# Attention inside a streaming layer: the division by the softmax sum is moved into the turning of the probabilities

## The chip, the cores and the metric

The kernel runs on one core of a Trainium2 chip. The metric is device time in microseconds. The kernel before takes 2365.14 us, the median of three runs (2364.72 to 2367.22).

## The reference, cut to what matters

One inference step of a hybrid layer over 1024 new prompt frames and 32 sample frames that continue a cached stream of 256. A normalised input is projected once; some columns feed a gated recurrence (8 heads), some feed latent attention (8 heads). Both results are gated, joined, projected by w_out and added to the input; a last normalisation follows. The change lies in the attention:

```python
s = (jnp.einsum('bqhr,bkr->bhqk', ql, c_kv)
     + jnp.einsum('bqhd,bkd->bhqk', qr, k_rope)).astype(jnp.float32) * scale
s = jnp.where(visible[None, None], s, -jnp.inf)
p = jax.nn.softmax(s, axis=-1).astype(c_kv.dtype)
return jnp.einsum('bhqk,bkr->bqhr', p, c_kv)
...
o_m = jnp.einsum('bthr,rhv->bthv', o_lat, w_uv).reshape(b, t, MLA_WIDTH) * jax.nn.silu(z_m)
```

All data are float32. Queries see keys block by block of 64 frames.

## The kernel before, in words

The program is a row of stages, each with its own block of instruction streams: `project` (the large input projection, more than half of the time), `recur`, `latents`, `attend`, and `project_out`. A stage begins when every engine has ended the one before.

`attend` goes through four pairs of heads. For each pair TensorE computes queries, keys and values (`chunk`, L1984, and L2098), then `attention` runs for the even head and for the odd one. Keys and values are laid out per head, and queries and keys are split into a high and a low part for products in float32r.

Within `attention(h)` there are nine query tiles: eight of 128 prompt queries and one of the 32 sample queries. A prompt tile t sees t + 1 key blocks of 128; the tiles come in the order 7, 0, 6, 1, 5, 2, 4, 3, so their widths are 1024, 128, 896, 256, 768, 384, 640 and 512 columns, 36 blocks in all. The sample's tile has 288 columns in 3 blocks. The loop has 12 steps `st`, numbered through all heads as `g = 9 h + st`, and is a software pipeline written out by hand. In step st:

- TensorE computes the scores of tile st (L2020, L2023), marked S{g}. In the same step it turns the probabilities of tile st - 2 (L2035), block by block of 128 keys, into the PSUM tiles `ptp`, marked T{g-2}_0 for the first four blocks and T{g-2}_1 for the rest; and it multiplies the values with the turned probabilities of tile st - 3 (L2054) into `oT`, marked O{g-3}. In steps 9 to 11 it also computes keys or rope queries that come later, except in the last head.
- VectorE masks the hidden corner of the scores of tile st (L1898) and takes the row maximum (L1900, max{g}). For tile st - 1 it takes the reciprocal of the row sums (L1905, inv{g-1}) and multiplies the probabilities by it in place (L1907, norm{g-1}). In odd steps the maximum comes first, in even steps the division. It copies the second half of the turned tile out of PSUM (L1926) and multiplies tile st - 3 of the result by the gate (L1936, mix{g-3}).
- ScalarE copies the first half of the turned tile (L1807) and computes the exponentials of tile st with their row sums (L1819, E{g}).

`probs` holds three tiles, `pT` two. At each head's beginning TensorE has nothing to turn until the first tile went through maximum, exponential and division.

All order across engines is by three counters, one per engine (`DVE`, `ACTS`, `PE`), whose values have names: `DVE.at("norm5")` is the count at which that instruction is done. `attention_names` lists the names in each engine's order.

GpSimd has one task in this stage (L1744 to L1750), for the last head alone: seven parts (`EARLY`) of the first w_out tile and of the joined result are split into high and low for `project_out`. Each part is a cast (L1748) and a subtraction (L1750). It waits for the transfers of these data, which SyncE issues after the last query chunk (L1735 to L1740), and for nothing of head 7. Its keys 5 to 11 only choose the semaphore to wait for; GpSimd takes the parts one after the other.

Of the kernel before, what the change touches and what calls it, by code (L numbers as in the profile page):

```python
# [10 lines left out]
P = 128  # L11
# [4 lines left out]
T = SEQ + DEC  # L16
EPS = 1e-6
HEADS = 8
# [870 lines left out]
class Marks:  # L889
# [8 lines left out]
    def done(self, instruction, name):  # L898
        assert self.names[self.next] == name, (name, self.names[self.next])
        self.next += 1  # L900
        instruction.then_inc(self.sem, 1)
# [635 lines left out]
def attend(nc, a, d, cols, ident, out, late):  # L1537


    with ExitStack() as ctx:  # L1540
        s = Space(nc, ctx, "mla")
        at, parts = 0, []
# [12 lines left out]
        NT = TOKEN_TILES  # L1555
# [15 lines left out]
        probs = s.sb("probs", [P, 3, SEQ])  # L1571
        pT = s.sb("pT", [P, 2, SEQ])
        gate, mix = (s.sb(n, [P, 2, T]) for n in ("gate", "mix"))
        nm, total, inv = (s.sb(n, [P, 3]) for n in ("nm", "total", "inv"))
        big = [s.ps(f"big{u}", [P, 1024]) for u in range(2)]
        small = s.ps("small", [P, 512])
        ptp = [s.ps(f"ptp{g}", [P, 512]) for g in range(2)]
# [5 lines left out]
        TILE = [(P * t, P, list(range(t + 1))) for t in ORDER] + [(SEQ, DEC, list(range(PROMPT_TILES, len(KEY_TILES))))]  # L1583
# [7 lines left out]
        def groups(x):  # L1591

            at, parts = 0, []
            for b in TILE[x][2]:
                parts.append((b, at, KEY_TILES[b][1]))
                at += KEY_TILES[b][1]
            return [parts[j:j + 4] for j in range(0, len(parts), 4)], at
# [38 lines left out]
        def attention_names(h):  # L1636
            i, e = divmod(h, 2)
            for st in range(NT + 3):
                g = NT * h + st
                for n in ("act", "dve"):  # L1640
                    if e == 0 and st in (4, 6):
                        names[n].append(f"w_{'k1' if st == 4 else 'q1'}_{i}")
                    if e == 1 and i + 1 < PAIRS and st in (4, 5, 6):
                        names[n].append(f"w_{('qr', 'q0', 'v')[st - 4]}_{i + 1}")
                if st < NT:
                    names["pe"].append(f"S{g}")
                if 0 <= st - 2 < NT:
                    two = len(groups(st - 2)[0]) > 1
                    names["pe"] += [f"T{g - 2}_0"] + [f"T{g - 2}_1"] * two
                    names["act"].append(f"T{g - 2}_0")  # L1650
                if st < NT:
                    names["act"].append(f"E{g}")
                if st >= NT:
                    if e == 0:
                        for n in ("pe", "act"):
                            names[n].append(f"k1{i}_{st - NT}")
                    elif i + 1 < PAIRS:
                        for n in ("pe", "act"):
                            names[n].append(f"qr{i + 1}_{st - NT}")
                top = [f"max{g}"] if st < NT else []  # L1660
                norm = [f"inv{g - 1}", f"norm{g - 1}"] if 0 <= st - 1 < NT else []
                names["dve"] += top + norm if st % 2 else norm + top
                if 0 <= st - 2 < NT and len(groups(st - 2)[0]) > 1:
                    names["dve"].append(f"T{g - 2}_1")
                if st >= NT and e == 0:
                    names["dve"].append(f"k1{i}_{st - NT}")
                if 0 <= st - 3 < NT:
                    names["pe"].append(f"O{g - 3}")
                    names["dve"].append(f"mix{g - 3}")
            if e == 0:  # L1670
                for n in ("pe", "act", "dve"):
                    names[n] += [f"k1{i}_{KCH - 1}"] + [f"q1{i}_{c}" for c in Q_CHUNKS]
# [11 lines left out]

        ring_in, v_in = [s.sem(f"ring_in{x}") for x in range(3)], s.sem("v_in")
        gate_in, mix_out = ([s.sem(f"{n}{e}") for e in range(2)] for n in ("gate_in", "mix_out"))
        masked = s.sem("masked")
        dup_in = [s.sem(f"dup_in{x}") for x in range(4)]
        block = ctx.enter_context(nc.Block())
        q_up = a["w_q_up"][0].rearrange("(k p) h n -> p k h n", p=P)  # L1690
# [50 lines left out]

        @block.gpsimd
        def _(pool):
            for n, (st, (raw_part, hi, lo)) in enumerate(EARLY.items()):  # L1744
                pool.wait_ge(w0_in if st < 7 else mix0_in[int(st > 8)], 16)
                if st == 11:
                    pool.wait_ge(DVE.sem, DVE.at(f"mix{NT * (HEADS - 1) - 1}"))
                pool.tensor_copy(hi, raw_part).then_inc(early_hi, 1)  # L1748
                pool.wait_ge(early_hi, n + 1)
                pool.tensor_tensor(lo, raw_part, hi.bitcast(F32), ALU.subtract).then_inc(early_lo, 1)  # L1750

        def ring_count(n):

# [111 lines left out]
        def _(dve):  # L1865
# [24 lines left out]
            def attention(h):  # L1890
                i, e = divmod(h, 2)

                def top(st):
                    g, n, width, u = NT * h + st, TILE[st][1], groups(st)[1], (NT * h + st) % 3
                    pe(f"S{g}")
                    if st < PROMPT_TILES:

                        dve.memset(SLOT[st][0:CHUNK, width - CHUNK:width], HIDDEN).then_inc(masked, 1)  # L1898
                        dve.wait_ge(masked, PROMPT_TILES * h + st + 1)
                    done(dve.tensor_reduce(nm[0:n, u:u + 1], SLOT[st][0:n, 0:width], AX.X, ALU.max, negate=True), f"max{g}")  # L1900

                def norm(st):
                    g, n, width, u = NT * h + st, TILE[st][1], groups(st)[1], (NT * h + st) % 3
                    act(f"E{g}")
                    done(dve.reciprocal(inv[0:n, u:u + 1], total[0:n, u:u + 1]), f"inv{g}")  # L1905
                    own(f"inv{g}")
                    done(dve.tensor_scalar(probs[0:n, u, 0:width], probs[0:n, u, 0:width], inv[0:n, u:u + 1], None, ALU.mult), f"norm{g}")  # L1907

                for st in range(NT + 3):
                    g = NT * h + st  # L1910
                    if e == 0 and st in (4, 6):
                        split("k1" if st == 4 else "q1", i)
                    if e == 1 and i + 1 < PAIRS and st in (4, 5, 6):
                        split(("qr", "q0", "v")[st - 4], i + 1)
                    if st % 2 and st < NT:
                        top(st)
                    if 0 <= st - 1 < NT:
                        norm(st - 1)
                    if st % 2 == 0 and st < NT:
                        top(st)  # L1920
                    if 0 <= st - 2 < NT and len(groups(st - 2)[0]) > 1:
                        k = sum(x[2] for x in groups(st - 2)[0][1])
                        pe(f"T{g - 2}_1")
                        if g - 4 >= 0:
                            pe(f"O{g - 4}")
                        done(dve.tensor_copy(pT[:, (g - 2) % 2, 512:512 + k], ptp[1][:, 0:k]), f"T{g - 2}_1")  # L1926
                    if st >= NT and e == 0:
                        k_rest(1, i, st - NT)
                    if 0 <= st - 3 < NT:
                        first, n, _ = TILE[st - 3]  # L1930
                        if st == 3:
                            dve.wait_ge(gate_in[e], 16 * i + 16)
                            if i > 0:
                                dve.wait_ge(mix_out[e], 16 * i)
                        pe(f"O{g - 3}")
                        done(dve.tensor_tensor(mix[:, e, first:first + n], oT[:, 0:n], gate[:, e, first:first + n], ALU.mult), f"mix{g - 3}")  # L1936
                if e == 0:
                    k_rest(1, i, KCH - 1)
                    for c in Q_CHUNKS:
                        q_rest(1, i, c)  # L1940
# [33 lines left out]
        def _(pe):  # L1974
# [13 lines left out]
            def attention(h):  # L1988
                i, e = divmod(h, 2)
                for st in range(NT + 3):  # L1990
# [34 lines left out]
                    if 0 <= st - 2 < NT:  # L2025
                        x = st - 2
                        n = TILE[x][1]
                        dve(f"norm{g - 2}")
                        for y, parts in enumerate(groups(x)[0]):
                            if y == 0 and g - 3 >= 0:  # L2030
                                act(f"T{g - 3}_0")
                            if y == 1 and g - 4 >= 0:
                                dve(f"T{g - 4 if x >= 2 else g - 2 - 3}_1")
                            for j, (b, at, m) in enumerate(parts):
                                last = pe.transpose(ptp[y][0:m, P * j:P * j + n], probs[0:n, (g - 2) % 3, at:at + m], ident[0:n, 0:n])  # L2035
                            done(last, f"T{g - 2}_{y}")
                    if st >= NT:
                        c = st - NT
# [412 lines left out]
```

## Time and profile before

| what | value |
| --- | --- |
| median of three runs | 2365.14 us |
| the profiled execution, its own time | 2363.83 us |
| its span, first to last instruction | 2362.0 us |
| TensorE busy | 2210.6 us, 94% |
| VectorE busy | 998.2 us, 42% |
| ScalarE busy | 726.0 us, 31% |
| GpSimd busy | 174.7 us, 7% |
| granted TensorE clock, mean | 0.974 |

The profile is of one execution. Busy time is the time in which an engine has an instruction under way. Matmuls are pipelined and overlap in the records, so the mean duration of one is longer than the distance from one to the next. PE stands for TensorE, PEld for its weight loads, DVE for VectorE, ACT for ScalarE, POOL for GpSimd, and L followed by a number for a line of the kernel. Head 0 of the attention begins near 1571 us of the span, and `project_out` begins at 1956.

### The profile page before, as it was taken

To read this page: it belongs to the slowest core of one execution; us is meant where nothing else is said; L and a number is where in the kernel's file an instruction comes from. 1 tells how busy PE (TensorE), PEld (TensorE's weight loads), DVE (VectorE), ACT (ScalarE), POOL (GpSimd) and SP (SyncE) were. 2 spreads that over 40 slices of the span, in tenths; PEclk is the share of its full clock that TensorE was granted. 3 is DMA by queue.
4 is the path that set the end of the run, shared out by engine and by line. 5 is a ranking of instruction groups with operands and counts; after the bars stand their busy time and mean duration, and the time that the engine had idled before them with its cause. 6 is when DMAs were issued, how large, how long until landed. Compare 5 with 4: busy or idle time off the path is not lost. (4 is left out here: it accounts for less than half of the span.)

```text
span 2362.0 us, 34681 instructions
## 1 busy us (share of the span) xinstructions
PE 2210.6 (94%) x14394; PEld 2145.4 (91%) x14394; DVE 998.2 (42%) x1600; ACT 726.0 (31%) x1162; POOL 174.7 (7%) x231
## 2 busy tenths in 40 slices
PE   5999999999999999999997996399999999999997
PEld 5999999999999999999996884298988989999997
DVE  5354444523321111111444663754455464555553
ACT  4322222212132222221112544333333343444433
POOL 1000000000001001002200330000000031000000
PEclk9999999999999999999998997699999999999998
DMA  5122212222123333334426665220211128576563
GB/s 161 51 79 70 81 63 73 63 72 79 56 90 108 101 106 108 100 108 94 81 67 172 162 150 170 73 60 19 78 51 46 38 80 235 152 223 189 162 186 113
DMA packets 378437, 246.15 MB, mean 104 GB/s; under 512 B 58829, under 2 KB 355582, under 8 KB 378182
## 3 DMA queue, kind: packets, MB, share of 16 engines
q1 hardware_dynamic: 367510, 211.58, 32.7%
q10 hardware_dynamic: 10800, 32.75, 3.5%
q8 instruction: 94, 1.54, 0.3%
q14 instruction: 33, 0.27, 0.0%
HBM read 182.20 MB, written 57.77 MB: 102 GB/s over the span
## 5 line engine op out<-in xcount | busy, mean ns | idle before, releaser
L830 PE MATMUL proj_acc<-h_hn_hi,proj_w_hi 128*128 128x352 f32 x2256 | 740.8, 328 | 0.0
L830 PE MATMUL proj_acc<-h_hn_hi,proj_w_lo 128*128 128x352 f32 x2256 | 723.2, 321 | 0.0
L830 PE MATMUL proj_acc<-h_hn_lo,proj_w_hi 128*128 128x352 f32 x2256 | 722.9, 320 | 0.0
L830 PEld LDWEIGHTS proj_acc<-h_hn_lo,proj_w_hi 128*128 128x128 f32 x2256 | 424.4, 188 | 4.7 <-issue 3.9
L830 PEld LDWEIGHTS proj_acc<-h_hn_hi,proj_w_hi 128*128 128x128 f32 x2256 | 423.2, 188 | 5.3 <-issue 4.2
L830 PEld LDWEIGHTS proj_acc<-h_hn_hi,proj_w_lo 128*128 128x128 f32 x2256 | 422.7, 187 | 0.0
L474 DVE TENSOR_TENSOR proj_w_lo<-proj_w_raw,proj_w_hi 128x2048 fp32r<-128x2048 f32 (+1 forms) x49 | 111.4, 2274 | 263.6 <-ACT proj_w_hi L333 262.9
L444 ACT ACTIVATE proj_conv<-proj_acc 128x352 f32<-128x352 f32 x72 | 33.4, 465 | 384.2 <-PE proj_acc L830 384.0
L1984 PE MATMUL mla_big<-all_late,mla_w_hi 128*128 128x352 f32 (+1 forms) x544 | 131.6, 326 | 7.8 <-DVE mla_w_lo L1877 7.8
L2383 PE MATMUL mixo_acc<-all_late 128*128 128x352 f32 x768 | 131.5, 328 | 3.4 <-PEq L1540 3.4
L2383 PEld LDWEIGHTS mixo_acc<-all_late 128*128 128x128 f32 x768 | 125.3, 192 | 3.6 <-issue 3.5
L2383 PE MATMUL mixo_acc<-all_late,mixo_w_hi 128*128 128x352 f32 x512 | 124.1, 325 | 0.0
L642 DVE TENSOR_SCALAR proj_conv<-proj_conv,all_cols 128x1059 f32<-128x1059 f32 x24 | 18.5, 772 | 245.5 <-ACT proj_conv L434 245.5
L573 DVE SCALAR_TENSOR_TENSOR proj_unit<-proj_side,proj_lam,proj_conv 128x128 f32<-128x128 f32 x128 | 36.0, 344 | 186.7 <-PE proj_side L783 186.7
L2296 DVE TENSOR_TENSOR mixo_yb<-mixo_back,mixo_xb 128x384 f32<-128x384 f32 (+1 forms) x48 | 28.9, 602 | 178.7 <-issue 161.5
L1984 PEld LDWEIGHTS mla_big<-all_late,mla_w_hi 128*128 128x128 f32 x544 | 93.1, 190 | 9.2 <-DVE mla_w_lo L1877 8.1
L333 ACT CAST proj_w_hi<-proj_w_raw 128x2048 fp32r<-128x2048 f32 (+1 forms) x49 | 92.9, 1897 | 22.5 <-PE proj_acc L830 12.2
L646 DVE SCALAR_TENSOR_TENSOR proj_conv<-proj_conv,all_cols 128x1059 f32<-128x1059 f32 x72 | 95.3, 1323 | 10.7 <-DVE proj_conv L642 2.9
L2054 PE MATMUL mla_oT<-mla_pT,mla_v_tok 128*128 128x128 f32 (+2 forms) x624 | 84.0, 278 | 8.4 <-DVE mla_mix L1936 4.0
L2054 PEld LDWEIGHTS mla_oT<-mla_pT,mla_v_tok 128*128 128x128 f32 (+1 forms) x624 | 76.3, 191 | 14.0 <-issue 12.7
L2383 PEld LDWEIGHTS mixo_acc<-all_late,mixo_w_hi 128*128 128x128 f32 x512 | 88.4, 188 | 0.2
L1984 PE MATMUL mla_big<-all_late,mla_w_lo 128*128 128x352 f32 (+1 forms) x272 | 86.7, 319 | 0.0
(310 smaller groups left out, 3428.4 us busy)
## 6 DMA issues: line engine op xcount, KB each, us to landing
proj_w_raw<-in_w_in SPq DMA_DIRECT2D x47, 1024.0 KB, 5.6
mixo_w_raw<-in_w_out SPq DMA_DIRECT2D x47, 1024.0 KB, 5.9
scratch_qkv<-proj_conv ACTq DMA_DIRECT2D x24, 529.5 KB, 2.8
rec_qkv<-scratch_qkv SPq DMA_DIRECT2D x8, 1536.0 KB, 8.0
scratch_gate<-proj_conv ACTq DMA_DIRECT2D x16, 528.0 KB, 2.7
proj_conv<-scratch_qkv SPq DMA_DIRECT2D x32, 256.0 KB, 3.1
proj_conv<-in_x_prompt SPq DMA_DIRECT2D x28, 256.0 KB, 3.1
mixo_xb<-in_x_prompt SPq DMA_DIRECT2D x48, 128.0 KB, 2.1
```

The costliest lines, as they stand in the source:

```text
L333: act.copy(w_hi[:, b, :, 0:n], w_raw[:, :, 0:n]).then_inc(hi_ready, 1)
L444: last = act.activation(act_out[:, b, NW * c:NW * c + NW], acc[b][c][:, 0:NW], ACT.Silu if kind == "gate" else ACT.Copy)
L474: dve.tensor_tensor(w_lo[:, b, :, 0:n], w_raw[:, :, 0:n], w_hi[:, b, :, 0:n].bitcast(F32), ALU.subtract).then_inc(lo_ready, 1)
L573: last = dve.scalar_tensor_tensor(to[:, c], pair(1 - x)[:, y, w], lam[:, c0 + c, h:h + 1], dT[:, c], ALU.mult, ALU.mult)
L642: dve.tensor_scalar(y, pre[:, b, 0:CONV], w[0], None, ALU.mult).then_inc(conv_step, 1)
L646: ins = dve.scalar_tensor_tensor(y, pre[:, b, n:n + CONV], w[n], y, ALU.mult, ALU.add)
L830: last = pe.matmul(acc[b][c][0:n, 0:NW], w[:, b, k, 0:n], h[:, k, cut], start=(k == 0 and x == 0), stop=(k == KT - 1 and x == 2))
L1984: last = pe.matmul(bank[:, 0:w], (w_hi, w_lo)[ww][:, n, k], (hi, lo)[xx][:, k, w * c:w * c + w], start=(k == 0 and j == 0), stop=(k == C_T ...
L2054: last = pe.matmul(oT[:, 0:n], v_tok[0:m, b, e], pT[0:m, (g - 3) % 2, P * j:P * j + n], start=(j == 0), stop=(j == len(parts) - 1))
L2296: dve.tensor_tensor(yb[:, u, 0:r], back[u][:, 0:P * r].rearrange("p (j n) -> p j n", n=P), xb[:, u, 0:r], ALU.add).then_inc(added, 1)
L2383: last = pe.matmul(acc[u][:, 0:NW], w[u][:, k], h[c % 2][:, k], start=(k == 0 and x == 0), stop=(k == KT - 1 and x == 2))
```

## The change

VectorE no longer multiplies the probabilities by the reciprocal of their sum. GpSimd builds, for each tile, a diagonal matrix with the 128 reciprocals on it, as the identity times the reciprocals spread over the columns, into one of three buffers. TensorE then doesn't turn the probabilities by a transpose against the identity, but multiplies them, as the stationary operand, with that diagonal: the result is the turned tile with each query's column scaled. It waits for GpSimd's semaphore `diag_s` instead of VectorE's name norm{g-2}. GpSimd waits for inv{g-1}, and for the turning of the tile that used the buffer before. Its instructions now run through all heads and steps, and in the last head each of the seven parts comes in its step, behind the diagonal of that step.

```diff
+        diag = s.sb("diag", [P, 3, P])
...
-                norm = [f"inv{g - 1}", f"norm{g - 1}"] if 0 <= st - 1 < NT else []
+                norm = [f"inv{g - 1}"] if 0 <= st - 1 < NT else []
...
         @block.gpsimd
         def _(pool):
-            for n, (st, (raw_part, hi, lo)) in enumerate(EARLY.items()):
+            def early_part(n, st):
+                raw_part, hi, lo = EARLY[st]
                 pool.wait_ge(w0_in if st < 7 else mix0_in[int(st > 8)], 16)
                 if st == 11:
                     pool.wait_ge(DVE.sem, DVE.at(f"mix{NT * (HEADS - 1) - 1}"))
                 pool.tensor_copy(hi, raw_part).then_inc(early_hi, 1)
                 pool.wait_ge(early_hi, n + 1)
                 pool.tensor_tensor(lo, raw_part, hi.bitcast(F32), ALU.subtract).then_inc(early_lo, 1)
+
+            for h in range(HEADS):
+                for st in range(NT + 3):
+                    g = NT * h + st
+                    if 0 <= st - 1 < NT:
+                        n, u = TILE[st - 1][1], (g - 1) % 3
+                        pool.wait_ge(DVE.sem, DVE.at(f"inv{g - 1}"))
+                        if g >= 4:
+                            pool.wait_ge(PE.sem, PE.at(f"T{g - 4}_{len(groups((st - 4) % NT)[0]) - 1}"))
+                        pool.tensor_tensor(diag[0:n, u, 0:n], ident[0:n, 0:n], inv[0:n, u:u + 1].to_broadcast([n, n]), ALU.mult).then_inc(diag_s, 1)
+                    if h == HEADS - 1 and st in EARLY:
+                        early_part(list(EARLY).index(st), st)
...
                     done(dve.reciprocal(inv[0:n, u:u + 1], total[0:n, u:u + 1]), f"inv{g}")
-                    own(f"inv{g}")
-                    done(dve.tensor_scalar(probs[0:n, u, 0:width], probs[0:n, u, 0:width], inv[0:n, u:u + 1], None, ALU.mult), f"norm{g}")
...
-                        dve(f"norm{g - 2}")
+                        pe.wait_ge(diag_s, g - 1)
...
-                                last = pe.transpose(ptp[y][0:m, P * j:P * j + n], probs[0:n, (g - 2) % 3, at:at + m], ident[0:n, 0:n])
+                                last = pe.matmul(ptp[y][0:m, P * j:P * j + n], probs[0:n, (g - 2) % 3, at:at + m], diag[0:n, (g - 2) % 3, 0:n], start=True, stop=True)
```

## Rows read from the trace of the kernel before

**Rows 1.** The page: busy us, share of the span and instructions of each engine.
```profile
PE 2210.6 (94%) x14394; PEld 2145.4 (91%) x14394; DVE 998.2 (42%) x1600; ACT 726.0 (31%) x1162; POOL 174.7 (7%) x231
```

**Rows 2.** Busy time by stretch: start:end, length, engines, granted clock, DMA share, GB/s.
```profile
1571.00:1928.00 357.00, 342.42 (x2388) 320.30 (x2387) 178.99 (x436) 126.49 (x290) 0.00 (x0) 1.00 0.15 46
1928.00:1956.00 28.00, 21.71 (x160) 19.20 (x158) 21.79 (x45) 10.70 (x29) 25.66 (x14) 0.99 0.36 133
...
1956.00:1960.00 4.00, 3.62 (x12) 3.65 (x13) 0.97 (x2) 0.00 (x0) 0.99 (x2) 0.50 0.59 176
```

**Rows 3.** Waits of TensorE, 1570 to 1957: us in total, times, longest.
```profile
PE mla_ptp L2035 <- DVE mla_probs L1907: 9.4, 9, 1.2
PE mla_oT L2054 <- DVE mla_mix L1936: 4.0, 5, 1.0
```

**Rows 4.** Groups of instructions, shapes apart: count, busy us, mean ns, idle before.
```profile
L2054 PE MATMUL mla_oT<-mla_pT,mla_v_tok 128*128 128x128 f32 x576 | 76.3, 278 | 8.0 <-issue 3.9 <-DVE mla_mix L1936 3.5 <-DVE mla_pT L1926 0.5
L2035 PE MATMUL mla_ptp<-all_ident,mla_probs 128*128 128x128 f32 x288 | 42.9, 276 | 9.2 <-DVE mla_probs L1907 9.2
```

**Rows 5.** Timeline of TensorE in head 2: start, us, instructions merged, idle before.
```profile
1672.21 0.40 PE L2020 MATMUL mla_big<-mla_k_hi,mla_q_hi 128*128 128x512 f32 x1
...
1676.93 0.34 PE L2023 MATMUL mla_big<-mla_kr,mla_q_lo 128*128 128x384 f32 x1
1678.42 1.09 PE L2035 MATMUL mla_ptp<-all_ident,mla_probs 128*128 128x128 f32 x8 [1.15 <-DVE mla_probs L1907]
1679.27 0.37 PE L2020 MATMUL mla_small<-mla_k_hi,mla_q_hi 128*128 128x256 f32 x1
...
1680.69 2.02 PE L2054 MATMUL mla_oT<-mla_pT,mla_v_tok 128*128 128x128 f32 x16 [0.48 <-issue]
...
1684.29 0.93 PE L2035 MATMUL mla_ptp<-all_ident,mla_probs 128*128 128x128 f32 x7
1685.06 0.39 PE L2054 MATMUL mla_oT<-mla_pT,mla_v_tok 128*128 128x128 f32 x2
...
1686.14 0.38 PE L2035 MATMUL mla_ptp<-all_ident,mla_probs 128*128 128x128 f32 x2
1686.45 1.80 PE L2054 MATMUL mla_oT<-mla_pT,mla_v_tok 128*128 128x128 f32 x14
1688.01 0.48 PE L2020 MATMUL mla_big<-mla_k_hi,mla_q_hi 128*128 128x512 f32 x1
```

**Rows 6.** Timeline of TensorE in head 3, the one wait inside the head.
```profile
1734.03 1.58 PE L2054 MATMUL mla_oT<-mla_pT,mla_v_tok 128*128 128x128 f32 x12 [1.04 <-DVE mla_mix L1936]
```

**Rows 7.** Timeline of VectorE in head 2, and one row of head 7.
```profile
1677.41 0.16 DVE L1905 RECIPROCAL mla_inv<-mla_total 128x1 f32<-128x1 f32 x1 [0.83 <-ACT mla_probs L1819]
1677.61 0.75 DVE L1907 TENSOR_SCALAR mla_probs<-mla_probs,mla_inv 128x1024 f32<-128x1024 f32 x1
...
1686.54 0.56 DVE L1900 TENSOR_REDUCE mla_nm<-mla_small 128x1 f32<-128x384 f32 x1
...
1939.25 2.31 DVE L1907 TENSOR_SCALAR mla_probs<-mla_probs,mla_inv 128x768 f32<-128x768 f32 x1
```

**Rows 8.** Timeline of GpSimd in head 7: the first, and three later ones.
```profile
1928.99 1.36 POOL L1748 CAST all_late<-mla_w_raw 128x1024 fp32r<-128x1024 f32 x1 [478.05 <-DMA mla_w_raw<-in_w_out]
...
1932.74 1.04 POOL L1748 CAST all_late<-mla_w_raw 128x1024 fp32r<-128x1024 f32 x1
...
1937.96 3.18 POOL L1750 TENSOR_TENSOR all_late<-all_late 128x1408 fp32r<-128x1408 f32 x1
...
1954.29 0.93 POOL L1750 TENSOR_TENSOR all_late<-mla_mix,all_late 128x352 fp32r<-128x352 f32 x1
```

**Rows 9.** Timeline of TensorE: head 7's first scores, its last product, the output projection.
```profile
1923.31 0.39 PE L2020 MATMUL mla_big<-mla_k_hi,mla_q_hi 128*128 128x512 f32 x1
...
1952.02 0.94 PE L2054 MATMUL mla_oT<-mla_pT,mla_v_tok 32*128 32x32 f32 x6 [0.48 <-DVE mla_mix L1936]
1956.38 5.91 PE L2383 MATMUL mixo_acc<-all_late 128*128 128x352 f32 x19 [3.43 <-PEq L1540]
```

More of the change, by code:

```diff
@@ L1686, in attend @@
         gate_in, mix_out = ([s.sem(f"{n}{e}") for e in range(2)] for n in ("gate_in", "mix_out"))
-        masked = s.sem("masked")
+        masked, diag_s = s.sem("masked"), s.sem("diag_s")
         dup_in = [s.sem(f"dup_in{x}") for x in range(4)]
```

## The prediction

> **What bounds the kernel now.** I read the busy totals first, then the busy time by stretch, the waits of TensorE, and the timelines of the four engines in one undisturbed head and in the last one. TensorE is busy 94% of the span and VectorE 42% [rows 1]. The stretch that the change touches runs from the first score of head 0 (1571) to the end of attention (1956). Of its first 357 us TensorE is busy 342.4 and VectorE 179.0, with the clock granted in full; GpSimd does nothing at all there [rows 2]. So for seven heads TensorE is the pace and 14.6 us are all the idle time that a relieved VectorE could give back. In the last 28 us the picture is another one: TensorE is busy 21.7 and GpSimd 25.7 [rows 2]. The waits say where TensorE's idle time sits: 9.4 us in 9 waits before the turning of probabilities, for L1907, eight of them at a head's start, and 4.0 us in 5 waits before the values' product, for L1936 [rows 3].
>
> **The price of a product against a turn.** The two have the same mean duration, 276 and 278 ns [rows 4], which is misleading, since matmuls overlap in the records. Two things count: how many records there are, and how far apart bursts start. A head has 39 blocks of probabilities (36 in the eight prompt tiles, 3 in the sample's), 312 in all. L2035 has one record for a block (288 records for 36 x 8), L2054, which multiplies the same 312 blocks with both operands in f32, has two (576 for 288 blocks) [rows 4]. Eight turns take 0.85 us up to the next burst (1678.42 to 1679.27), seven take 0.77: 1.62 / 15 = 0.108 us each. Fourteen records of L2054, seven blocks, take 1.56 (1686.45 to 1688.01): 0.223 us a block [rows 5]. Probabilities times a diagonal is an f32 product of L2054's form, so I take 0.223 for it: 0.115 us more a block, 4.5 us a head, 35.9 in all, before cover. The bounds: not less than nothing, if a diagonal product went at a turn's price; not more than 0.16 (two records at the 0.135 that L2054 would need if each kept half of its 278 ns).
>
> The Trainium skill, "TensorE: Matmul & The Clock Gate", section Terms, says that the transposing mode is four times faster for FP32. These rows give 0.223 / 0.108 = 2.1 times, so trace and page differ and the sum goes by the trace. By the page the extra would be three turns, 0.32 us a block and 101 us in all.
>
> **Heads 0 to 6.** At a head's start TensorE waits. Today the sum's reciprocal starts at 1677.41, takes 0.16, the division of 1024 columns runs from 1677.61 for 0.75 [rows 7], and the turning starts at 1678.42. The new chain is reciprocal, a hop of some 0.1, GpSimd's 128 x 128 product, hop. That product is not in the trace. GpSimd's tensor_tensor takes 3.18 us for 1408 columns and 0.93 for 352 [rows 8], a line of 2.13 ns a column, so 0.93 - 224 x 0.00213 = 0.45 us for 128; its bounds are 0.27 (the slope alone) and 0.93. I take 0.45. The turning then starts at 1678.15, 0.27 earlier. Eight blocks at 0.223 end at 1679.93, the scores between (0.67) at 1680.60, the ninth block at 1680.83, and the first values' product starts at 1680.85 instead of 1680.69 [rows 5]: VectorE's copy of the second half (0.68) is done by 1680.65, because its division is no longer ahead of it. So nine extra passes (1.03 us) cost only 0.16. The other 30 blocks of the head lie in a stream with no gap: 3.45 us. A head costs 0.16 + 3.45 = 3.6, seven cost 25.3.
>
> In heads 1, 3 and 5 TensorE also waits 1.04 us for L1936 ahead of a values' product of 12 records [rows 6]. Through the passes ahead of it (0.16 + 0.80 + 0.23 + 0.69 + 0.35) TensorE comes there 2.2 us later, while VectorE's chain to it moves by about 0.5 at most (half of tile 2's turning, which ScalarE copies first) and loses a division of about 0.4. The wait goes: 3 x 1.04 = 3.1 us back. Heads 0 to 6: 25.3 - 3.1 = 22.2 us.
>
> The diagonals elsewhere are built in time: in this head tile 4 has its reciprocal some 2.5 us before TensorE turns it. The 72 divisions that go (0.29 to 0.83 us undisturbed) lie on an engine that is half idle; beyond the places named they are worth nothing. The added wait on GpSimd's queue has nothing behind it in heads 0 to 6.
>
> **The last head: GpSimd's queue.** Here GpSimd splits weights and mix tiles for the output projection, seven parts, back to back from 1928.99 to 1955.22, 26.2 us with no wait between [rows 8]. They start when w_out lands, 5.7 us after head 7's first scores (1923.31) [rows 9], and end last but for one DMA; the projection starts 1.2 us after them. The change writes the diagonals into the same queue, by step: step 5 is diagonal 4, then part 1; step 6 is diagonal 5, then part 2; and so on. So part 1 can't start before tile 4 has its reciprocal, at step 5. In the undisturbed head step 5's scores end 13.93 us after the first scores (1672.21 to 1686.14) [rows 5]; add 0.16 and 0.80 for the passes up to there, 0.7 for the maximum of step 5 (0.56 [rows 7] and the masking), 0.15 for the reciprocal, 0.55 for the diagonal: 16.2 us, thus 1939.5 on today's clock of that head instead of 1928.99. Then 26.2 us of parts and four diagonals of 0.53 with their gaps, 28.3: 1967.8.
>
> One relief: L1907 takes 2.31 us for 768 columns there [rows 7], against 0.83 with GpSimd idle; the two hold each other up, and some of GpSimd's parts are also longer than their twins (1.36 against 1.04 for one cast). Without the divisions I take 0.8 off: 1967.0. With the same distance to the start of the projection, less a little for the DMA that no longer ends beside it, the projection starts at about 1967.8 instead of 1956.38: +11.4 us. This has TensorE inside it: it would wait for diagonals 6 to 8 behind parts of 3.7 to 4.9 us, but would be done at about 1961, with the last store at 1964. The projection starts at half clock today as well (0.50 in the first 4 us, after 3.4 us of idle) [rows 2, 9], so a longer idle time costs no new ramp; I allow 2 us for its phase.
>
> The Trainium skill, "SBUF — State Buffer", section Who interferes with whom, has an exclusive lock on a port pair that GpSimd and a tensor_scalar of VectorE in a 2-port mode share: the loser waits out the whole instruction. The 2.31 us bears it out. By it GpSimd's parts would lose all their stretches, some 1.5 us, and the sum would be 0.7 lower.
>
> **The sum.** 22.2 + 11.4 = 33.6 us. The profiled execution took 2363.8 for a span of 2362.0, so 2397.4; the median of the runs shown, 2365.1, lies 1.3 above it. I predict 2398.5.
>
> **Rivals.**
> (a) GpSimd's queue costs nothing: the parts slip in between or don't end the stage. Then head 7 costs TensorE's own 3.6 and the sum is 25.8: 2391. For it: GpSimd has slack in its last microseconds only if another engine ends later. Against: its parts are gapless today, and 16.2 us of waiting ahead of them is more than the slack of 1.2.
> (b) The last head is worse: the diagonals cost 0.93 us on GpSimd, or TensorE, starved between diagonals 6 and 8, falls to 1.2 GHz early and stays there into the projection. Eight starts at +0.48 and four diagonals at +0.48 are 5.8 us, a slower ramp 2 to 3: 2404 to 2407.
> (c) Faster: the passes aren't what paces the stage. If TensorE's array time has room, so that a diagonal product costs a turn's price, only the waits count: the 14.6 us idle in heads 0 to 6 go, the last head still costs about 8: 2365.1 - 6.6 = 2358.5. The equal means (276, 278) speak for it; the doubled record count and the burst distances against. It decides below an extra of 0.024 us a block (6.6 / 273 blocks).
> (d) The product takes four turns. With rows: 312 x 3 x 0.108 = 101, less 8 x 0.9 and 3.1 of cover, with the last head's 7.8 beyond its own passes: about 99 us, 2464. L2054's two records for a block speak against it.
> (e) The change doesn't do what it says: the diagonal product is issued with one record, as a turn is. Then (c).
>
> **Chances.** Forecast 0.74, (a) 0.08, (b) 0.12, (c) with (e) 0.03, (d) 0.01, something else that is slower 0.02. The range holds (a) in part and (b): 2388 to 2407. About 0.2% is what a measurement of this kernel can tell from no change. Faster 0.02, same 0.02 (the middle between (c) and the forecast), slower 0.96.
>
> **What would show it.** L2035 (its successor line) with 624 records; bursts of it at about 0.11 us a record; the stretch of heads 0 to 6 longer by 22 us, near 379; no wait of TensorE over 1 us for L1936 in heads 1, 3 and 5; in the first turning of a head a wait shorter by about 0.3. In the last head the first GpSimd part some 16 us behind the head's first scores, diagonals of about 0.45 us between parts, TensorE waiting some 3 us each for diagonals 7 and 8, and the projection starting 44 to 45 us after the head's first scores instead of 33. The forecast is wrong if the bursts stay at 0.108 a block, or if GpSimd's last part isn't what releases the projection.

## The result and the profile after

The changed kernel takes 2396.33 us, the median of four runs (2394.23 to 2401.63), against 2364.93 for the kernel before on the same chip. The ratio is 1.0132, with a 95% interval of 1.012 to 1.0145: slower by 31 us. The forecast was 2398.5, in a range of 2388 to 2407.

The page after gives the busy time of the engines. TensorE has 312 more records, one for each block of probabilities, and 35.6 us more of busy time; VectorE has 37.5 us less, GpSimd 25 more [rows 1].

```profile
PE 2246.2 (94%) x14706; PEld 2185.7 (91%) x14706; DVE 960.7 (40%) x1528; ACT 725.1 (30%) x1162; POOL 199.7 (8%) x303
```

The time can be placed with three rows of TensorE's timeline: the first scores of head 0, the first scores of head 7, and the first product of the output projection. After the change (start, us, instruction):

```profile
1566.58 0.40 PE L2032 MATMUL mla_big<-mla_k_hi,mla_q_hi 128*128 128x512 f32 x1
...
1944.42 0.39 PE L2032 MATMUL mla_big<-mla_k_hi,mla_q_hi 128*128 128x512 f32 x1
...
1987.19 3.27 PE L2395 MATMUL mixo_acc<-all_late 128*128 128x352 f32 x10 [4.38 <-PEq L1540]
```

And before, the row that stands for head 0 (the other two are in [rows 9]). Head 0 begins here and not near 1571, where I had placed it; TensorE's idle time is the same 14.6 us over the 357 us from 1566 to 1923.

```profile
1566.75 0.40 PE L2020 MATMUL mla_big<-mla_k_hi,mla_q_hi 128*128 128x512 f32 x1
```

Heads 0 to 6 take 1944.42 - 1566.58 = 377.84 us instead of 356.56: 21.28 more. Head 7, from its first scores to the projection, takes 42.77 instead of 33.07: 9.70 more. What lies ahead of head 0 and behind the projection's start differs by 0.3 us together. The spans, 2392.7 and 2362.0, differ by 30.7.

The timeline of head 2 after the change shows both sides of the bargain. The first turning begins 5.89 us after the head's first scores instead of 6.21, since the wait for VectorE's division is gone. But eight blocks are 16 records and take 1.81 us to the next burst, and seven are 14 records and take 1.57 [rows 5]:

```profile
1677.87 0.40 PE L2032 MATMUL mla_big<-mla_k_hi,mla_q_hi 128*128 128x512 f32 x1
...
1683.76 2.05 PE L2047 MATMUL mla_ptp<-mla_diag,mla_probs 128*128 128x128 f32 x16 [0.84 <-POOL mla_diag L1762]
1685.57 0.36 PE L2032 MATMUL mla_small<-mla_k_hi,mla_q_hi 128*128 128x256 f32 x1
...
1686.64 2.02 PE L2066 MATMUL mla_oT<-mla_pT,mla_v_tok 128*128 128x128 f32 x16
...
1690.25 1.73 PE L2047 MATMUL mla_ptp<-mla_diag,mla_probs 128*128 128x128 f32 x14
1691.82 0.39 PE L2066 MATMUL mla_oT<-mla_pT,mla_v_tok 128*128 128x128 f32 x2
```

GpSimd's timeline in head 7 shows the queue. Diagonals stand between the parts; the first part starts at 1960.90, 16.5 us after the head's first scores, where it was 5.7 [rows 8, 9], and from there no row has an idle time. The last instruction ends at 1986.83, and the projection starts 0.36 later:

```profile
1960.55 0.40 POOL L1762 TENSOR_TENSOR mla_diag<-all_ident,mla_inv 128x128 f32<-128x128 f32 x1 [4.35 <-DVE mla_inv L1919]
1960.90 1.04 POOL L1750 CAST all_late<-mla_w_raw 128x1024 fp32r<-128x1024 f32 x1
1962.01 2.37 POOL L1752 TENSOR_TENSOR all_late<-mla_w_raw,all_late 128x1024 fp32r<-128x1024 f32 x1
1964.34 0.40 POOL L1762 TENSOR_TENSOR mla_diag<-all_ident,mla_inv 128x128 f32<-128x128 f32 x1
...
1969.90 3.15 POOL L1752 TENSOR_TENSOR all_late<-all_late 128x1408 fp32r<-128x1408 f32 x1
1973.01 0.40 POOL L1762 TENSOR_TENSOR mla_diag<-all_ident,mla_inv 128x128 f32<-128x128 f32 x1
...
1985.91 0.92 POOL L1752 TENSOR_TENSOR all_late<-mla_mix,all_late 128x352 fp32r<-128x352 f32 x1
```

TensorE waits for the diagonals of tiles 7 and 8, which come right behind a part (timeline of TensorE, head 7):

```profile
1973.46 1.16 PE L2047 MATMUL mla_ptp<-mla_diag,mla_probs 128*128 128x128 f32 x8 [2.74 <-POOL mla_diag L1762]
...
1978.18 0.80 PE L2047 MATMUL mla_ptp<-mla_diag,mla_probs 32*32 32x32 f32 x6 [2.44 <-POOL mla_diag L1762]
```

The waits of TensorE over the whole stretch: those for L1936 are down from 4.0 us in five waits to 0.5 in one [rows 3].

```profile
PE mla_ptp L2047 <- POOL mla_diag L1762: 11.9, 10, 2.7
...
PE mla_oT L2066 <- DVE mla_mix L1948: 0.5, 1, 0.5
```

### The profile page after: what moved, and what is told of

The parts are those of the page before. It is cut to its first block and busy times, and to the rows that moved or that the text cites. A ratio compares the mean times of both kernels' runs of the same rounds, so it can differ in the third digit from the quotient of the medians.

```text
span 2392.7 us, 35374 instructions
## 1 busy us (share of the span) xinstructions
PE 2246.2 (94%) x14706; PEld 2185.7 (91%) x14706; DVE 960.7 (40%) x1528; ACT 725.1 (30%) x1162; POOL 199.7 (8%) x303
## 3 DMA queue, kind: packets, MB, share of 16 engines
q8 instruction: 96, 1.57, 0.3%
## 5 line engine op out<-in xcount | busy, mean ns | idle before, releaser
L2047 PE MATMUL mla_ptp<-mla_diag,mla_probs 128*128 128x128 f32 (+2 forms) x624 | 82.9, 276 | 11.9 <-POOL mla_diag L1762 11.9
L2047 PEld LDWEIGHTS mla_ptp<-mla_diag,mla_probs 128*128 128x128 f32 (+2 forms) x624 | 75.8, 189 | 17.1 <-POOL mla_diag L1762 14.8
```

The source lines that it names most:

```text
L2047: last = pe.matmul(ptp[y][0:m, P * j:P * j + n], probs[0:n, (g - 2) % 3, at:at + m], diag[0:n, (g - 2) % 3, 0:n], start=True, stop=True)
```

## The experiments

All times are read in the same way: heads 0 to 6 (from head 0's first scores to head 7's), and head 7 (to the projection's first product). The differences are against the kernel before, from one profiled execution each; the ratios are of timed runs, with their 95% intervals.

| kernel | median us | ratio | heads 0 to 6 | head 7 |
| --- | --- | --- | --- | --- |
| before | | 1 | 356.56 | 33.07 |
| changed | 2396.33 | 1.0132 [1.012, 1.0145] | 377.84 (+21.28) | 42.77 (+9.70) |
| e1_passes_only | 2392.70 | 1.0112 [1.0095, 1.0129] | 379.84 (+23.28) | 37.05 (+3.98) |
| e2_queue_only | 2367.47 | 1.001 [1.0001, 1.002] | 350.59 (-5.97) | 41.02 (+7.95) |
| e3_head7_as_before | 2388.14 | 1.0091 [1.0075, 1.0108] | 377.71 (+21.15) | 33.07 (0.00) |
| e4_diagonal_by_vector | 2389.05 | 1.0101 [1.0084, 1.0118] | 376.63 (+20.07) | 36.34 (+3.27) |
| e5_float32r_by_vector | 2364.31 | 0.9995 [0.9985, 1.0005] | 355.37 (-1.19) | 32.18 (-0.89) |
| e6_float32r_by_gpsimd | 2368.88 | 1.0011 [1.0002, 1.002] | 351.50 (-5.06) | 41.08 (+8.01) |
| e7_late_weights | 2363.17 | 0.9985 [0.9976, 0.9994] | 352.30 (-4.26) | 33.10 (+0.03) |
| e8_float32r_late_weights | 2360.56 | 0.9971 [0.996, 0.9983] | 355.03 (-1.53) | 32.26 (-0.81) |
| e9_float32r_split_work | 2357.43 | 0.9965 [0.9951, 0.9978] | 348.86 (-7.70) | 32.50 (-0.57) |

The kernel before had a median of 2365.58 beside e1 to e4, 2366.38 beside e5 to e8, and 2366.26 beside e9. In the eleven profiles head 0's first scores lie anywhere from 1566.3 to 1572.2 us. The stages ahead are the same in all kernels, so their length moves a single execution by up to 6 us whatever the attention does. The medians include this and the last two columns don't. The changed kernel and e3, which are the same in heads 0 to 6, differ there by 0.13 us. So differences of a few us are read from the columns.

### e1: the records of TensorE alone

```diff
-    last = pe.transpose(ptp[y][0:m, P * j:P * j + n], probs[0:n, (g - 2) % 3, at:at + m], ident[0:n, 0:n])
+    last = pe.matmul(ptp[y][0:m, P * j:P * j + n], probs[0:n, (g - 2) % 3, at:at + m], ident[0:n, 0:n], start=True, stop=True)
```

> The kernel before, with one edit: the probabilities, already divided by VectorE, are multiplied with the identity as an f32 product instead of being turned; GpSimd keeps its old order. It holds the extra records of TensorE and nothing of the diagonals or of GpSimd's queue. Theory (two records of 0.11 us for a block against one): 0.115 us more for each of 30 blocks of a head, and some 0.4 us at its start, since the first turning starts no earlier than before; 3.9 us for each of heads 0 to 6, less 1.0 in each of heads 1, 3 and 5, and about 3 in head 7, where existing waits take some: 24 + 3 = 27 us, 2392. Rival, the passes are free and GpSimd's queue is the whole price: 2365. Rival, a product costs four turns: 2455.

It came out at 2392.7, 27.1 above the kernel before, where the theory gave 27. That it is so near is luck: heads 0 to 6 grow by 23.28 where 24 was said, and head 7 by 3.98 where 3 was said. Heads 2, 4 and 6 grow by 3.9 each. The group of the turning has two records for a block, as L2054 has [rows 4], at the same mean duration as a turn:

```profile
L2035 PE MATMUL mla_ptp<-all_ident,mla_probs 128*128 128x128 f32 x576 | 76.4, 278 | 9.3 <-DVE mla_probs L1907 9.2
```

So (c), (d) and (e) of the rivals fall: the array's time for a second record is paid, and it is one record more and not three.

### e2: GpSimd's queue and VectorE's relief, without the records

```diff
-    last = pe.matmul(ptp[y][0:m, P * j:P * j + n], probs[0:n, (g - 2) % 3, at:at + m], diag[0:n, (g - 2) % 3, 0:n], start=True, stop=True)
+    last = pe.transpose(ptp[y][0:m, P * j:P * j + n], probs[0:n, (g - 2) % 3, at:at + m], ident[0:n, 0:n])
```

> The changed kernel, with one edit: TensorE turns by a transpose against the identity again, though it waits for the diagonals that GpSimd still builds. The division by the sum is left out of the result. It holds GpSimd's queue and VectorE's relief, and no extra record of TensorE. Theory: heads 0 to 6 gain 0.8 us each at their start and 0.4 in heads 1, 3 and 5, about 7 us; head 7 loses some 8.5, since GpSimd's first part waits for tile 4 and 26.3 us follow it: 2366 to 2367, with the projection 41 to 42 us behind head 7's first scores instead of 33. Rival, the queue hides its parts: 2357 to 2358. Rival, VectorE paces the stage: below 2350.

2367.5, half a microsecond above the range that was expected. Heads 0 to 6 gain 5.97 where 7 was said, head 7 loses 7.95 where 8.5 was said. The wait for GpSimd in head 7 is there without a single extra record. In GpSimd's timeline the first part starts at 1934.71, 14.7 us after the head's first scores (1919.99), and the projection comes at 1961.01:

```profile
1934.37 0.40 POOL L1762 TENSOR_TENSOR mla_diag<-all_ident,mla_inv 128x128 f32<-128x128 f32 x1 [3.57 <-DVE mla_inv L1919]
1934.71 1.04 POOL L1750 CAST all_late<-mla_w_raw 128x1024 fp32r<-128x1024 f32 x1
```

Rival (a), that the queue costs nothing, is out. The two runs also show that the parts don't simply add: in heads 0 to 6 records alone cost 23.28 and relief alone gives 5.97, which would leave 17.3, and the changed kernel pays 21.28. Idle time of TensorE was 14.6 us there [rows 2]; the longer turning fills some of the same waits that the relief would shorten, and they can be filled once. In head 7, 3.98 and 7.95 make 11.9 against 9.70: the extra records run while TensorE would wait for GpSimd.

### e3: head 7 as before

```diff
+    if h == HEADS - 1:
+        own(f"inv{g}")
+        done(dve.tensor_scalar(probs[0:n, u, 0:width], probs[0:n, u, 0:width], inv[0:n, u:u + 1], None, ALU.mult), f"norm{g}")
...
-    if 0 <= st - 1 < NT:
+    if h < HEADS - 1 and 0 <= st - 1 < NT:
...
+    # head 7: the transpose against ident, behind norm; the other heads: the product with diag, behind diag_s
```

> The changed kernel in heads 0 to 6, the kernel before in head 7: there VectorE divides, TensorE transposes, and GpSimd's seven parts have no diagonals ahead of them. Theory: what the change costs is 21 us in heads 0 to 6 and 9.7 in head 7, and they add: 2365 + 21 = 2386, head 7 at 33 us from first scores to the projection. Rival, the two interact, so that a late stage end only hides or shifts a cost that head 7's start already has: 2378 or less, or 2392 and more.

2388.1, 2 us more than expected and between the two ends of the rival. In the profile it is 21.15 and 0.00: head 7 goes back to its 33.07 exactly, and heads 0 to 6 keep their price. The two terms add.

```profile
1949.76 0.39 PE L2035 MATMUL mla_big<-mla_k_hi,mla_q_hi 128*128 128x512 f32 x1
...
1982.83 0.63 PE L2404 MATMUL mixo_acc<-all_late 128*128 128x352 f32 x1 [3.43 <-PEq L1540]
```

### e4: the diagonals by VectorE

```diff
-    pool.tensor_tensor(diag[0:n, u, 0:n], ident[0:n, 0:n], inv[0:n, u:u + 1].to_broadcast([n, n]), ALU.mult).then_inc(diag_s, 1)
+    done(dve.tensor_scalar(diag[0:n, u, 0:n], ident[0:n, 0:n], inv[0:n, u:u + 1], None, ALU.mult), f"norm{g}")
```

> The changed kernel, but VectorE builds the diagonals (128 columns instead of up to 1024 divided) and GpSimd has its old order. Theory: heads 0 to 6 cost 19 to 21 us as the turning starts 0.1 to 0.2 us earlier in each; head 7 costs only its own passes, 2 to 3 us: 2387 to 2389. Rival, it is GpSimd's diagonals that slow heads 0 to 6 by their latency or by holding VectorE up: below 2380. Rival, head 7's price is the passes and not the queue: 2396.

2389.05 and 20.07 in heads 0 to 6: as expected, by the smaller price at the head's start. In head 7 it is 3.27 against an expected 2 to 3, and against 9.70 with GpSimd's diagonals. Who builds the diagonal matters where GpSimd has other work, and hardly elsewhere.

### e5 and e6: one record for a block

```diff
-        probs = s.sb("probs", [P, 3, SEQ])
+        probs = s.sb("probs", [P, 3, SEQ], F32R)
...
-        diag = s.sb("diag", [P, 3, P])
+        diag = s.sb("diag", [P, 3, P], F32R)
```

e6 is the changed kernel with these two lines, e5 is e4 with them.

> The changed kernel with the probabilities and the diagonals written as float32r, both rounded; GpSimd's order is that of the change. Theory: one record for a block, so it equals the run that kept the transposes: heads 0 to 6 at 350 to 352 us, head 7 at 41 us to the projection, 2366 to 2369. Rival, as above: 2390 or more.

> The kernel in which VectorE builds the diagonals and GpSimd has its old order, with the probabilities and the diagonals written as float32r; both are so rounded before their product. Theory: a float32r product has one record, whose distance in the scores of 128 columns is 0.11 us, the same as a turn's; so only VectorE's relief is left. Heads 0 to 6 gain 6 to 7 us, head 7 some 0.5 to 1: 2357 to 2359, faster than the kernel before. Rival, the price of a product lies in its being a product with a diagonal and not in the second record: 2385 or more.

e6 came as foretold, 2368.9, with heads 0 to 6 at 351.50 and head 7 at 41.08; it stands within 1 us of e2 in both. The group has one record for a block again:

```profile
L2047 PE MATMUL mla_ptp<-mla_diag,mla_probs 128*128 128x128 f32 x288 | 42.0, 273 | 10.8 <-POOL mla_diag L1762 10.8
```

So the price of the change in heads 0 to 6 is the second record of an f32 product, and not the diagonal.

e5 missed: 2364.3 where 2357 to 2359 was expected, and not to be told from the kernel before. Its heads 0 to 6 take 3.87 us more than those of e6, which has the same products and GpSimd's diagonals, and the traces give three parts of it. First, VectorE's diagonals stand in its own queue. In head 2 its copy of the second half of the turned tile starts 7.24 us after the head's first scores, and in e6 at 7.04; heads 2 and 4 take 40.06 us each in e5 and 39.86 in e6. That is 0.2 us a head, 1.4 in all. Second, the wait for the gated product stayed almost whole: 1.02 us in each of heads 1, 3 and 5, against 1.04 before and 0.57 in e6. VectorE's diagonal (0.29 us) takes most of the 0.4 us that the division had in the chain to it [rows 3, 6]. These heads are 0.3 us longer by it, 0.9 in all:

```profile
PE mla_oT L2061 <- DVE mla_mix L1943: 3.5, 4, 1.0
```

The third part is the clock, 1.6 us. In head 6 of this run it was granted at 0.66 in a stretch of 5 us, and that head took 41.68 us instead of the 40.06 of heads 2 and 4; the section on the hardware has more of it. The rest of the miss was in the expectation: even e6 gains only 5.06 us in heads 0 to 6, where 6 to 7 was said for e5.

### e7: the one wait inside a head

```diff
-    if e == 1 and i + 1 < PAIRS and st in (4, 5, 6):
-        split(("qr", "q0", "v")[st - 4], i + 1)
+    if e == 1 and i + 1 < PAIRS and st in (4, 5):
+        split(("qr", "q0")[st - 4], i + 1)
...
+    if e == 1 and i + 1 < PAIRS and st == 8:
+        split("v", i + 1)
```

This is VectorE's loop of the kernel before; its list of names moves with it.

> The kernel before with one edit: VectorE's share of splitting the next pair's value weights comes at the end of step 8 of heads 1, 3 and 5 instead of at the beginning of step 6. Theory: the wait of 1.04 us for L1936 in each of these heads goes, 3.1 us: 2362. Rival, another wait takes its place (the maximum of tile 6, ScalarE's copy): 2364 to 2365.

Heads 0 to 6 lose 4.26 us, more than the 3.1 expected; the ratio is 0.9985. The timeline of the kernel before, read by distances, has it: three turns at 0.108 from 1732.44 end at 1732.76, and the next burst comes at 1734.03, so the wait is 1.27 us and not the 1.04 of [rows 6], which counts from the modelled end of the last matmul. Each of heads 1, 3 and 5 is shorter by 1.42 us; what the other 0.15 us are isn't shown.

```profile
1732.44 0.55 PE L2035 MATMUL mla_ptp<-all_ident,mla_probs 128*128 128x128 f32 x3
```

### e8 and e9: putting them together

e8 is e5 with e7's edit. e9 has the float32r tiles and e7's edit too, but GpSimd builds the diagonals of heads 0 to 6 and VectorE those of head 7:

```diff
+    if h == HEADS - 1:
+        own(f"inv{g}")
+        done(dve.tensor_scalar(diag[0:n, u, 0:n], ident[0:n, 0:n], inv[0:n, u:u + 1], None, ALU.mult), f"norm{g}")
```

> The first and the third of these edits together: VectorE's diagonals in float32r, both operands rounded, and the late split of the value weights. Theory: the diagonals leave some 0.5 us of wait in each of heads 1, 3 and 5, which the late split takes: 1.5 to 2 us below the first run, 2355.5 to 2357. Rival, they overlap in full: as the first run.

> Float32r probabilities and diagonals (both rounded), the late split of the value weights, GpSimd building the diagonals in heads 0 to 6 and VectorE in head 7, where GpSimd has its old order. Theory: the parts add. Heads 0 to 6 took 351.5 us with GpSimd's float32r diagonals; the late split takes the 0.6 us waits of heads 1, 3 and 5 away: 349.8; head 7 takes 32.2 as with VectorE's diagonals, against 33.07: 7.6 us in all below the kernel before if the clock stays up in every head, 2357 to 2359. Rival: TensorE's clock falls at the start of some heads, as it did in the earlier float32r run with VectorE's diagonals, at 1.6 us a head: 2360 to 2364.

e8 took 2360.6. That is 3.8 below e5, not 1.5 to 2, and still above the expected 2357. The moved split gives 1.2 us in each of heads 3 and 5 (63.3 instead of e5's 64.5). But its profiled execution has the fall of the clock in three heads and e5's in one, which takes back nearly all that the moved split gives. The medians differ more than the two profiles do, and how often the clock falls in the other runs isn't known. e9 took 2357.4, in the expected 2357 to 2359: 348.86 us in heads 0 to 6, with the clock at 1.0 in all of them, and 32.50 in head 7. It has the lowest ratio, 0.9965, though timed runs alone don't tell it from e8, whose interval overlaps. Unlike the kernel before and e7 it rounds the probabilities.

```profile
1567.38 0.40 PE L2040 MATMUL mla_big<-mla_k_hi,mla_q_hi 128*128 128x512 f32 x1
...
1916.24 0.39 PE L2040 MATMUL mla_big<-mla_k_hi,mla_q_hi 128*128 128x512 f32 x1
...
1948.74 0.63 PE L2406 MATMUL mixo_acc<-all_late 128*128 128x352 f32 x1 [3.44 <-PEq L1540]
```

## Why the prediction was right, step by step

**The price of a product: right.** 0.115 us more a block was said. The bursts after the change give 1.57 / 7 = 0.224 us a block. e1 has the records alone at 27.1 us, e6 without the second record has e2's head times within 1 us. (The upper bound was slightly off: half of 278 ns is 0.139 us and not 0.135.)

**A head's start: right.** The first turning was to begin 0.27 us earlier and began 0.32 earlier. The first values' product was to come 0.16 later, and comes 8.77 us after the first scores (1677.87 to 1686.64) instead of 8.48 [rows 5]: 0.29 later. VectorE's copy, which I had done in time, now waits for the longer turning itself: it starts 7.98 us after the first scores and ends at 8.67, where I had the end at 8.44. Heads 0, 2, 4 and 6 grow by 3.6 to 3.7 us (40.35 to 44.02 for head 2), the number said. Some of that is luck: the start costs 0.13 more than I had, and the rest of the head 0.07 less (3.38 instead of 3.45).

**The wait in heads 1, 3 and 5: mechanism right, size off.** It is gone, as said. It was worth more than 1.04 us a head: 1.27 by the distance, and 1.42 by what e7 gains. Heads 1, 3 and 5 grow by 2.2 to 2.3 us where 3.6 - 1.04 = 2.6 was said, and so heads 0 to 6 cost 21.28 and not 22.2.

**The last head: mechanism right, size off by 1.7.** The first part was to start 16.2 us after the head's first scores (the terms given add to 16.3) and started 16.5 after. Behind it 27.5 us were said (28.3 less 0.8) and 25.9 came. The terms: the seven parts take 24.7 us without VectorE's divisions beside them, 1.5 less than their 26.2, where I took 0.8 off; and four diagonals take 1.2 with their gaps where I had 2.1, since one lasts 0.40 and not 0.45, the next cast starts 0.35 after its start, and the fourth, of the sample's tile, is only 32x32. From GpSimd's end to the projection it is 0.36 us, where I had 0.8. Together: 11.4 + 0.3 - 0.7 - 0.9 - 0.4 = 9.7. With the 0.9 of heads 0 to 6, the 33.6 of the sum becomes the 31.0 that the two profiles show.

One reading was wrong, though nothing in the sum hangs on it. The 0.83 us that I gave for a division of 768 columns with GpSimd idle is the mean over all eight heads, the 2.31 among them. The seven undisturbed ones take 0.62, and undisturbed divisions go from 0.29 to 0.75 us.

The rule of the Trainium skill, "SBUF — State Buffer", section Who interferes with whom, gave the better number: by it the parts lose all their stretches, 1.5 us. e2 has the same parts as the changed kernel, each at its short duration (1.04 for the cast that took 1.36 in [rows 8]). And e4, where VectorE's diagonal is a tensor_scalar too, shows the lock from the other side: 8 of them take 1127 ns on average in head 7, with GpSimd at work, and 286 in heads 0 to 6. (Groups of VectorE's instructions in e4, first heads 0 to 6, then head 7.)

```profile
L1914 DVE TENSOR_SCALAR mla_diag<-all_ident,mla_inv 128x128 f32<-128x128 f32 x56 | 16.0, 286 | 2.0
...
L1914 DVE TENSOR_SCALAR mla_diag<-all_ident,mla_inv 128x128 f32<-128x128 f32 x8 | 9.0, 1127 | 0.3
```

**TensorE inside the last head: right.** It waits 2.74 and 2.44 us for diagonals 7 and 8 where some 3 were said, and its last product starts at 1981.21, well before GpSimd's end.

**Rival (b): half of it came, and cost nothing.** TensorE's clock did fall early: it is 0.50 in all of the 7 us ahead of the projection, where it was 0.99 over the last 28 us before [rows 2]. TensorE has only 2.33 us of work in them, and GpSimd's queue ends last, so the slower products don't show in the time. The slower ramp didn't come. The projection starts at half clock as it did (0.50, then 0.77 and 1.00 in stretches of 4, 4 and 6 us), and its length is the same within 0.2 us. The 2 us that I allowed for it weren't needed, and a diagonal takes 0.40 us and not the 0.93 of this rival. The stretches after the change:

```profile
1980.00:1987.00 7.00, 2.33 (x10) 1.86 (x9) 2.95 (x3) 0.00 (x0) 6.68 (x5) 0.50 0.20 80
...
1987.00:1991.00 4.00, 3.81 (x13) 3.85 (x14) 0.97 (x2) 0.00 (x0) 0.99 (x2) 0.50 0.67 198
1991.00:1995.00 4.00, 4.00 (x22) 4.00 (x21) 0.00 (x0) 1.80 (x1) 0.00 (x0) 0.77 1.10 360
1995.00:2001.00 6.00, 6.00 (x40) 5.92 (x40) 2.85 (x2) 1.56 (x3) 0.00 (x0) 1.00 1.17 295
```

## What to carry to other kernels

Here, folding a scale into a turn on TensorE was free of array time only where the product had no more records than the turn. Count the records in the group and the distance between bursts; the mean durations, 276 and 278 ns here, don't show the difference. When work is moved to an idle engine, look for the one stretch in which it isn't idle: an in-order queue that is gapless there and ends the stage makes every microsecond of waiting ahead of it a microsecond of the kernel. And the same idle time of the bound engine can't be both filled by new work and given back by a relief.

## What the runs showed of the hardware

In heads 0 to 6 of the eleven profiled executions TensorE's clock fell only in two kernels, both in float32r with VectorE's diagonals (e5 in one head, e8 in three). In e8 head 2 has a mean of 0.72 in 5 us after idle times of about 0.7 and 0.5 us at its start, and takes 41.67 us; head 4, with the same idle time and the same work in the like stretches, keeps 1.00 and takes 40.05. (Stretches of e8: length, TensorE, granted clock, DMA share, GB/s.)

```profile
1675.00:1680.00 5.00, 4.32 (x25) 1.00 0.00 0
1680.00:1685.00 5.00, 4.53 (x29) 0.72 0.27 108
1780.00:1785.00 5.00, 4.32 (x25) 1.00 0.00 0
1785.00:1790.00 5.00, 4.53 (x35) 1.00 0.27 108
```

Between the two levels of 1.2 and 2.4 GHz a mean of 0.72 is a bit over half of the stretch at the lower one, and it cost 1.6 us a head. All four falls come at the same place, 8.2 to 8.4 us after a head's first scores, just behind the second idle time. The kernel before has idle times of 1.15 and 0.48 us in the same place [rows 5] and kept its clock in every head. What decides between a head with a fall and one without stays open: no run varied it.
